# GpSimd in place of VectorE for the residual adds at stage boundaries of a two-layer decoder step

**Profile.** One profiled execution on the slowest core, in us unless ns is written; L12 is line 12 of the kernel. 1 busy time (PEld: TensorE's weight loads), 2 busy tenths in 40 slices (PEclk: granted clock), 3 DMA queues, 4 the chain that ended last, 5 costly groups with the idle time before them and its releaser, 6 DMA issues. The chain is left out here.

```text
span 2396.1 us, 43002 instructions
## 1 busy us (share of the span) xinstructions
PE 2335.8 (97%) x18858; PEld 2248.1 (94%) x18858; DVE 1166.1 (49%) x1903; ACT 842.1 (35%) x1365; POOL 55.1 (2%) x78
## 2 busy tenths in 40 slices
PE   8999999999999999999999999999999999999997
PEld 8999999998679999999999999999886799999997
DVE  5333434776557333334763333356756563333346
ACT  5222223442445222323552222244425442222245
POOL 0000000021000000000000000000300000000000
PEclk9999999999999999999999999999999999999999
DMA  4222233221752222332222222323218322223321
GB/s 168 88 88 88 93 98 90 89 73 58 290 182 87 88 88 88 97 97 89 86 80 88 88 88 89 97 81 98 86 43 347 135 84 86 87 86 106 95 82 64
DMA packets 77801, 247.54 MB, mean 103 GB/s; under 512 B 14424, under 2 KB 21856, under 8 KB 77664
## 3 DMA queue, kind: packets, MB, share of 16 engines
q1 hardware_dynamic: 76304, 244.39, 31.7%
q10 hardware_dynamic: 1360, 1.20, 0.1%
HBM read 238.68 MB, written 6.88 MB: 102 GB/s over the span
## 5 line engine op out<-in xcount | busy, mean ns | idle before, releaser
L1194 ACT CAST wh<-raw 128x1024 fp32r<-128x1024 f32 (+2 forms) x362 | 372.1, 1029 | 1025.2 <-PE psum L572 928.7
L572 PE MATMUL psum<-xh,wh 128*128 128x272 f32 x3440 | 722.1, 291 | 4.8 <-DVE wl L1653 1.5
L572 PE MATMUL psum<-xh,wl 128*128 128x272 f32 x3440 | 713.8, 289 | 0.0
L572 PE MATMUL psum<-xl,wh 128*128 128x272 f32 x3440 | 711.6, 288 | 0.0
L1653 DVE TENSOR_TENSOR wl<-raw,wh 128x1024 fp32r<-128x1024 f32 (+2 forms) x362 | 434.8, 1202 | 281.0 <-ACT wh L1194 280.2
L572 PEld LDWEIGHTS psum<-xh,wh 128*128 128x128 f32 x3440 | 543.4, 189 | 10.4 <-issue 5.7
L572 PEld LDWEIGHTS psum<-xl,wh 128*128 128x128 f32 x3440 | 542.8, 189 | 0.0
L572 PEld LDWEIGHTS psum<-xh,wl 128*128 128x128 f32 x3440 | 539.2, 190 | 0.0
L572 PE MATMUL psum<-hh,wl 128*128 128x272 f32 x1232 | 255.0, 288 | 0.0
L572 PE MATMUL psum<-hh,wh 128*128 128x272 f32 x1232 | 254.7, 288 | 0.0
L572 PE MATMUL psum<-hl,wh 128*128 128x272 f32 x1232 | 254.0, 288 | 0.0
(11 more groups left out here) (303 smaller groups left out, 2194.1 us busy)
## 6 DMA issues: line engine op xcount, KB each, us to landing
raw<-in_weights SPq DMA_DIRECT2D x338, 512.0 KB, 3.5
kv<-in_kc SPq DMA_DIRECT2D x32, 672.0 KB, 8.9
kv<-in_vc SPq DMA_DIRECT2D x32, 672.0 KB, 6.5
raw<-in_weights SPq DMA_DIRECT2D x16, 320.0 KB, 4.8
raw<-in_weights SPq DMA_DIRECT2D x8, 384.0 KB, 6.0
x<-in_x SPq DMA_DIRECT2D x4, 544.0 KB, 7.3
out_x<-x SPq DMA_DIRECT2D x8, 272.0 KB, 2.2
out_v<-z SPq DMA_DIRECT2D x2, 816.0 KB, 4.1
```

The costliest lines, as they stand in the source:

```text
L572: ins = pe.matmul(T(t)[:, h, :], w, r[:, h, :], start=first and n == 0, stop=last and n == 2)
L1194: act.copy(wh[:, G % RING, 0:n], raw_of(G)[:, 0:n]).then_inc(hi.sem, 1)
```

**Timings so far.**

| | before |
|---|---|
| time, median of 3 (lowest to highest) | 2401.77 us (2400.11 to 2403.14) |
| profiled execution: time, span | 2397.87 us, 2396.1 us |
| PE busy | 2335.8 us, 97% |
| VectorE (DVE) busy | 1166.1 us, 49% |
| ScalarE (ACT) busy | 842.1 us, 35% |
| GpSimd (POOL) busy | 55.1 us, 2% |
| granted TensorE clock | 0.992 |

**Computes.**

```python
def _rms(x, g):
    xf = x.astype(jnp.float32)
    y = xf * lax.rsqrt(jnp.mean(jnp.square(xf), axis=-1, keepdims=True) + EPS)
    return (y * g.astype(jnp.float32)).astype(x.dtype)

def _layer(x, pe, w, cache):
    f1 = _swiglu(_rms(x, w['g_f1_pre']), w['w_f1_gate'], w['w_f1_up'], w['w_f1_down'])
    x = x + 0.5 * _rms(f1, w['g_f1_post'])
    ymix, st = _token_mixing(_rms(x, w['g_mix_pre']), w, cache)
    x = x + _rms(ymix, w['g_mix_post'])
    f2 = _swiglu(_rms(x, w['g_f2_pre']), w['w_f2_gate'], w['w_f2_up'], w['w_f2_down'])
    x = x + 0.5 * _rms(f2, w['g_f2_post'])
    gate = jax.nn.sigmoid(_rms(x, w['g_ple_pre']) @ w['w_ple_gate'])
    x = x + _rms(gate * (pe.astype(x.dtype) @ w['w_ple_proj']), w['g_ple_post'])
    return x, st
```

**Patch.** In seven of the eight joins (all but that of the last layer's m = 3, which has a function of its own) the add to x goes from VectorE to GpSimd, which had been idle there. VectorE keeps the scaling of block k + 1 and then forms the lo part of block k - 2, so two blocks behind instead of one; the last two follow at k = 7. GpSimd's adds wait for the scaled block, and signal ScalarE as VectorE's did.

```diff
-            def join(L, m, y, g, h, ks, Ln=None, q=None, g_pre=None):
+            def join(L, m, y, g, h, ks, Ln, q, g_pre):
...
                 for k in ks:
                     if k == 0:
                         scaled(0)
                     if k < KT - 1:
                         scaled(k + 1)
-                    ve.wait_ge(yn_ready.sem, yn_ready.at(L, n + k + 1))
-                    ve.tensor_tensor(x[:, k, h], x[:, k, h], y[k][:, h], ALU.add).then_inc(xn_ready.sem, 1)
-                    if k and q is not None:
+                    if k >= 2:
+                        lo_part(k - 2)
+                    if k == KT - 1:
                         lo_part(k - 1)
-                    if k == KT - 1 and q is not None:
                         lo_part(k)
...
+                def add_to_x(m, y):
+                    for h in range(2):
+                        for k in range(KT):
+                            po.wait_ge(yn_ready.sem, yn_ready.at(L, (2 * m + h) * KT + k + 1))
+                            po.tensor_tensor(x[:, k, h], x[:, k, h], y[k][:, h], ALU.add).then_inc(xn_ready.sem, 1)
+
+                add_to_x(0, Y_FF)
...
                 po.memset(qbd[:], 0.0).then_inc(qz_ready.sem, 1)
+                add_to_x(1, Y_OUT)
+                add_to_x(2, Y_FF)
+                if L + 1 < DEPTH:
+                    add_to_x(3, Y_Z)
                 steps.end()
```

More of the change, by code:

```diff
@@ L1673, in lo_part @@
                                             ALU.mult, ALU.subtract).then_inc(nl_ready.sem, 1)
-                n = (2 * m + h) * KT
                 ve.wait_ge(r1_ready.sem, r1_ready.at(L, 2 * m + h + 1))
```

**After the run.** Slower: a run takes 0.58% more time than it did.

The changed kernel takes 2414.57 us (median of 4, 2414.05 to 2415.08) against 2400.94 us for the kernel before, measured again beside it: slower by 13.6 us, a ratio of 1.0058 with a 95% interval of 1.0046 to 1.0069. The profiled execution of before, at 2397.87 us, is faster than any of the four timed beside the change (the lowest took 2399.30 us); that of after took 2415.08 us, so the two traces differ by 17.2 us, more than the medians do.

What follows compares the result with a forecast made beforehand. TensorE was taken to bound the kernel, waiting for xl only 10.3 us in all. Terms of -2.4 (m = 1), -1.0 (m = 3) and +0.6 (m = 0) summed to -2.8 us: 2398.5 us expected, range 2392.5 to 2406.

Steps and rivals of the forecast that it cites:

- the pace becomes TensorE's own: At the joins, blocks without VectorE's 0.43 us add go from 1.18 us to TensorE's 1.13 us, worth 0.4 us a half.
- strongest way to slower: At m = 0, 1, 3 GpSimd's adds exceed 1.13 us and set the pace: 2425 us, half 2410; chance of slower 0.21.
- The latency of a first block hardly falls; the 1.64 us wait stays.: At m = 1, two more scalings replace two adds before the first lo part, so TensorE's 1.64 us wait remains.
- At m = 0 the first lo part moves behind the weight chunk's: a new wait of 0.9 us.: At m = 0, TensorE newly waits 0.9 us, the faster second half returns 0.6: +0.3 us in each layer.
- m = 1 and m = 3 (embedding gate to the next layer): VectorE gets ahead from the fourth block, second half starts some 0.8 us sooner: -1.2 us each m = 1, -1.0 m = 3.
- m = 2: At m = 2 the embedding matmuls hide the join, so no change in time was counted there.

**Why the prediction was wrong.**

The prediction was 2398.5 us (2392.5 to 2406), a small gain; measured were 2414.57 us, a loss of 13.6 us against 2400.94.

**The main cause.** A GpSimd add that reads SBUF and a VectorE operation with two SBUF inputs hold each other up: a VectorE operation that began during an add ended some 0.3 us after it, and took up to twice its time. Beside the adds VectorE's scalings took 1.00 instead of 0.49 us, so that a block (scaling and lo part) took 1.33 us on VectorE, more than the 1.18 us that it took with the add still on VectorE, and more than TensorE's 1.13 us. TensorE's listed waits for xl rose from 10.3 to 20.3 us. Two runs show it from both sides. With idle adds of the same size on GpSimd at three boundaries, beside the unchanged VectorE program and with nothing waiting for them, the kernel before lost 24 us. With the adds of the changed kernel replaced by memsets, which read nothing and together took longer (1.10 us), the scalings were back at 0.49 to 0.50 us and the kernel at 2399.01 us, the time of before within 0.1%. Putting operations that only write in place of the adds is worth 15.6 us (2414.57 - 2399.01), all of the loss and a little more. The trace of the changed kernel says the same: a GpSimd copy of 4x4, no addition but a read, takes 2.26 instead of 0.28 us beside a VectorE sum with two SBUF inputs, and an eviction on VectorE with one input in PSUM lies wholly inside an add and takes its usual 0.43 us.

The Trainium skill, "SBUF — State Buffer", section "Who interferes with whom", has this rule: "A DVE instruction with two SBUF inputs contends with a GpSimd instruction that reads SBUF, not with one that only writes it". The same section says that a VectorE operation with at most one SBUF input, outside its two-port modes, does not contend. This case's runs agree on all three counts: a scaling takes 1.00 instead of 0.49 us beside an add and 0.50 beside a memset, and an eviction with one input in PSUM keeps its 0.43 us.

**The step that failed: "the pace becomes TensorE's own".** The prediction took the add, 0.43 us, off VectorE's 1.18 us a block and had the rest run beside GpSimd's add at no cost, so that TensorE's 1.13 us would set the pace. It priced VectorE's scaling and lo part at what they take while GpSimd is idle, and the add on GpSimd from a row taken at another place, 0.7 us. An add that began with VectorE idle took 0.78 us, near enough, and those beside its operations 0.96 us. The miss was to add up two engines as if they were independent: the 0.43 us a block taken from VectorE came back as 0.5 us on each held scaling. Over the whole kernel the scalings of the two FFNs' outputs average 810 instead of 498 ns, and the lo parts 590 instead of 496. The prediction's own strongest way to slower had GpSimd's adds setting the pace by being over 1.13 us beside VectorE's work, 2425 us, or 2410 us at half strength. Its direction was right and the engine wrong: most adds took about 0.96 us, and VectorE, held by them, set the pace. That the loss came near its lower price is luck, since the holding was in none of its terms.

**"The latency of a first block hardly falls; the 1.64 us wait stays."** This was said of m = 1, the boundary from the mixer to the second FFN. The wait rose: TensorE's first wait there is 2.86 us in layer 0, as its row after shows:

```profile
727.96 0.39 PE L589 MATMUL psum<-xh,wh 128*128 128x272 f32 x1 [2.86 <-DVE xl L1672]
```

With memsets in place of the adds, in the same order, it is 1.94 us, so 0.9 us of the rise goes with the held operations and 0.3 us with the later order and the way over GpSimd. The prediction also put two more scalings in front of the first lo part; by the diff it is one more (four scalings, where three and two adds stood before).

**"At m = 0 the first lo part moves behind the weight chunk's: a new wait of 0.9 us."** The number is right, and in part by luck:

```profile
410.57 0.39 PE L589 MATMUL psum<-xh,wh 128*128 128x272 f32 x1 [0.92 <-DVE xl L1672]
```

With memsets in place of the adds the wait is 0.65 us; the chunk's lo part, itself held by an add, took 1.50 instead of 1.23 us. Nor was it given back in the second half, as the sum had it, because VectorE's blocks there took 1.33 instead of 1.18 us: +2.4 us for the boundary (first FFN to mixer) instead of +0.3.

**m = 1 and m = 3 (embedding gate to the next layer): -1.2 and -1.0 us forecast, +4.0 and +3.7 measured.** With memsets for adds, that is without the holding, these boundaries came to -0.75 and +0.3 us and m = 0 to +0.05 us in the traces, a sum over the kernel of -1.1 us against the forecast -2.8. So most of the error is the holding; beyond it the gain was overrated by some 1.7 us, which is too small to be told from the medians. **m = 2: no change forecast, and none seen.**

**What the order adds.** Forming the lo parts two blocks behind, with the adds left on VectorE, cost 7 us, 1.5 to 1.65 us a boundary (m = 2 apart), since each half's first lo part starts later; the adds moved with the lo parts one behind cost 6.6 us; together they cost 13.6. So the later order is not harmless: undoing it alone halves the loss. With the same order, no adds on VectorE and nothing holding it, the kernel is not slower than before: the first lo parts still come later, and the faster blocks return it. That VectorE's spare time is what pays for the order is read from these runs; it was not varied by itself.

**What to carry to other kernels.**

Work that reads SBUF is not moved from VectorE to GpSimd for free while VectorE runs operations with two SBUF inputs: count the VectorE operations with two SBUF inputs that will run beside the moved ones, and charge each with the rest of the GpSimd operation that it meets, beside GpSimd's own longer time. An idle copy of the moved work, started beside the old program with nobody waiting for it, shows this before anything is rearranged; it is a sign and not a price, since here it cost 24 us at three boundaries, more than the change itself, with the adds still on VectorE and held too. A deeper software pipeline (lo parts two blocks behind) lengthens the fill of every short stage, here by 0.8 us a half of eight blocks with the adds on VectorE, and pays only if the pace then gets faster.

**What the runs showed of the hardware.**

The holding goes both ways. One add of after that begins while VectorE is idle, and the weight chunk's lo part that begins during it:

```profile
407.83 0.78 POOL L2380 TENSOR_TENSOR x<-x,y_ff 128x272 f32<-128x272 f32 x1 [0.38 <-DVE y_ff L1677]
408.19 1.50 DVE L1653 TENSOR_TENSOR wl<-raw,wh 128x1024 fp32r<-128x1024 f32 x1 [0.44 <-ACT wh L1194]
```

The add takes 0.78 us here and 0.96 beside a lo part that began before it, and the chunk's lo part 1.50 instead of 1.23 us. Three held operations of 272 columns ended some 0.30 us after the add that they met: a scaling that took 1.00 us (424.03 against 423.72), a sum of squares that began later in its add and took 0.66 instead of 0.43 us (728.83 against 728.53) and, with idle adds beside, a lo part that took 0.99 us (741.85 against 741.55). So the lost time depends on how much of the add is left, and twice the time is not a fixed price.

TensorE also lost some of its clock. Windows of after in the second half of m = 1, whose columns are the window, busy time of each engine and the granted clock (third from the end):

```profile
740.00:742.00 2.00, 0.24 (x2) 0.02 (x1) 2.00 (x3) 1.69 (x4) 2.00 (x4) 1.00 0.00 0
742.00:744.00 2.00, 1.66 (x11) 1.51 (x12) 2.00 (x4) 1.69 (x4) 1.62 (x2) 0.99 0.00 0
744.00:746.00 2.00, 2.00 (x11) 2.00 (x10) 2.00 (x4) 1.22 (x3) 1.25 (x3) 0.50 0.00 0
746.00:748.00 2.00, 2.00 (x13) 2.00 (x12) 2.00 (x4) 1.31 (x4) 1.62 (x2) 0.65 0.00 0
```

After a stretch with 0.24 us of work in 2 us, the granted clock fell to 0.50, the 1.2 GHz level, and came back; before, it stayed at 1.00 at this boundary. It fell likewise at m = 3 and at m = 1 of layer 1, and not at m = 0. Why is open: at this same m = 1 it stayed at 1.00 after the longer wait of 2.86 us in the first half. What it cost can be estimated from the time between the last lo part's end and L1213, ScalarE's first step of 1/rms of x behind the boundary: 7.72 us before at m = 0, 1 and 3; after, 8.41 us at m = 0, where the clock held, and 9.2 to 9.4 us at m = 1 and m = 3. By that, 0.8 to 1.0 us of the loss at each of the three boundaries is clock, some 2.7 of the 16.65 us that the boundaries lose in the traces. That is an estimate; no run varied the clock by itself.
